# Delta keys computed from x as loaded: the modulation's scale in the weights, root and shift applied to the products

## Chip, cores and metric

The kernel runs on the 8 cores of one Trainium2 chip. Every core computes the 128 output rows of its own block and everything they depend on, without exchanging data with the others. The metric is the device time of the slowest core in microseconds.

## Reference, cut to what matters

```python
shift, scale, gate = split(silu(c) @ ada_w + ada_b, 3)
h = rms_norm(x, norm_g) * (1.0 + scale[:, None]) + shift[:, None]
p = h @ w_in          # attention q k v z, delta q k v z, beta/decay inputs, merge gates
qkv = causal_short_conv(concatenate([dn_q, dn_k, dn_v]), conv_w)      # four taps, then SiLU
qb, kb = l2_norm(qb), l2_norm(kb)
beta, log_decay = sigmoid(dn_b), -exp(dn_a_log) * softplus(dn_a + dn_dt_bias)
o_dn = gated_delta_rule(qb, kb, vb, beta, log_decay)                  # chunked
y = sigmoid(merge_sb) * (o_sb @ w_branch_sb) + sigmoid(merge_dn) * (o_dn @ w_branch_dn)
return x + gate[:, None] * (y @ w_out)
```

All sizes are SEQ = D_MODEL = 1024, float32. rms_norm divides a token's row by the root of its mean square.

## The kernel before, in words

**Layout.** x lies transposed in SBUF (`xt`): 8 tiles `kt` of 128 channels by 1024 tokens. Each float32 operand of a large product is split into a rounded high part and a low remainder (`hhi`/`hlo`, `w1hi`/`w1lo`, `w3hi`/`w3lo`, `kv_hi`/`kv_lo`), and `three` (L239 to L241) issues three matmuls for one product. ScalarE makes the high parts and copies out of PSUM, VectorE or GpSimd make the low parts. Each engine has its order written out by hand, and semaphores connect them.

**First stage, the delta keys.** ScalarE squares the tiles of x, VectorE adds the squares (`sqsum`), TensorE sums them over partitions with a matrix of ones, ScalarE takes the root by logarithm and exponential (`root`, two halves of 512 tokens), VectorE refines it (`refine`). The modulation of tile `kt` comes from its 1 MB tile `ada`: `modulation_rows` (16 short matmuls, L340), a copy to SBUF (L404), `modulation` (L347) and `factors` (L416, L417), which give the columns `shift` and `g1` (the latter with norm_g in it). VectorE multiplies x in place by `g1` and the root (L471), ScalarE adds the shift for `hhi` (L424), VectorE makes `hlo` (L477). TensorE then does the key units `u` (128 keys by 512 tokens, one PSUM bank each): for every `kt` the seven units 0, 2, 4, 6, 1, 3, 5, with rows and modulation of a later tile between them, and unit 7 alone at the end. ScalarE copies the eight banks to `dnT` (L1401).

**Second stage.** Eight `unit`s of 24 matmuls multiply `hhi`/`hlo` with the first group `kv` of 264 columns (attention keys, beta and decay inputs). Meanwhile VectorE runs four key convolutions (`conv`, L740 to L744), ScalarE their SiLU.

**Third stage.** It has 48 steps `s`, each a quarter of a `d_unit` (values and queries of the delta branch; unit `m` is s // 4, every third unit is half as wide). `BACK_AT`, `DECAY_AT` and `PROD_AT` say after which steps key rows are turned, decays are made and key products are taken; `CONV_AT`, `QCONV_AT` place convolutions on VectorE. `decayed` (L975) scales each product. SyncE issues the loads in one order of its own, each behind its wait. The part of that order which matters later is

```python
to_blocks(sp, 0)
load_w3(sp, 6)
to_blocks(sp, 1)      # 1 MB to DRAM, waits for the eighth `decayed`
spill(sp, 0)          # 1 MB to DRAM, waits for the scaled attention keys
load_w3(sp, 7)        # 512 KB, weights of the twelfth d_unit, steps 44 to 47
from_blocks(sp)
```

**Later stages.** Products with the second and third groups `kv`, between which VectorE solves the triangular blocks (`solve_blocks`, L1061, L1063), scales values (`scale_values`, L1026) at TensorE's value rows, then the scan over eight token blocks, the attention and the output.

## Time and profile before

| | us |
|---|---|
| Median of 3 runs | 444.46 (439.61, 444.46, 474.07) |
| Profiled execution, its own time | 438.65 |
| Its span (slowest of 8 cores; the others 435.0 to 436.4) | 436.9 |
| TensorE busy in the span | 402.1 (92%) |
| VectorE, ScalarE, GpSimd busy | 283.4, 183.5, 74.3 |
| Mean granted TensorE clock | 0.975 |

The span runs from the first to the last instruction of a core, and 1.75 us of the profiled time lie around it. The profiled execution is below all three runs, so it is compared with itself first. A busy share of 92% says little about a single stage.

### The profile page before, as it was taken

What the parts mean: (1) busy time and instruction counts of PE and PEld (TensorE: products, weight loads), DVE (VectorE), ACT (ScalarE), POOL (GpSimd) and SP (SyncE); (2) the same over time, 40 slices, a digit from 0 to 9 for tenths busy, and PEclk for the clock granted to TensorE, in tenths of its full rate; (3) what the DMA queues carried; (4) which work ended last, traced back from release to release, by engine and by line L of the source; (5) the groups of instructions that cost most, each with busy time, mean ns of one, the idle gap of its engine ahead of it and who ended that gap; (6) DMA issues with size and microseconds to landing.
All of it is one profiled execution on the core that took longest, in us unless ns stands there. A gap on an engine that the chain in (4) does not pass through costs nothing.

```text
span 436.9 us, 7890 instructions; the slowest of 8 cores (435.0 to 436.9 us)
## 1 busy us (share of the span) xinstructions
PE 402.1 (92%) x3318; PEld 360.5 (83%) x3318; DVE 283.4 (65%) x438; ACT 183.5 (42%) x350; POOL 74.3 (17%) x33
## 2 busy tenths in 40 slices
PE   5979999999999999899979999999979779995987
PEld 5956777899788988788879989999978678985975
DVE  1558534492629889999973723433588997999332
ACT  2474334453683543214312321413138865767010
POOL 0000000302656232204010710212153000000000
PEclk9999999999999999999999999999998888998999
DMA  7999730040211135674036325053285996758401
GB/s 178 344 292 315 254 100 2 1 146 0 98 49 50 61 133 186 188 243 156 2 98 157 49 98 194 2 163 127 98 287 196 296 289 235 255 201 278 182 0 48
DMA packets 26694, 66.06 MB, mean 151 GB/s; under 512 B 15650, under 2 KB 17698, under 8 KB 20516
## 3 DMA queue, kind: packets, MB, share of 16 engines
q1 hardware_dynamic: 26660, 65.57, 46.9%
q8 instruction: 26, 0.43, 0.4%
q14 instruction: 8, 0.07, 0.1%
HBM read 57.70 MB, written 7.87 MB: 150 GB/s over the span
## 4 chain that ended last, share of the span: by engine, by line
PE 58%; DVE 25%; issue 6%; ACT 5%; DMA 4%; SPq 1%; POOL 0%; DVEq 0%; ACTq 0%
PE psum L239 13%; PE psum L241 12%; PE psum L240 12%; DMA xt<-xT 4%; DVE blocks L1063 3%; PE psum L1994 3%; PE psum L247 3%; DVE cacc L744 3%; DVE stick L1832 3%; DVE outer L1061 2%; DVE own_lo L1664 2%; PE psum L1175 2%; PE psum L1197 2%; ACT own_hi L1656 1%; PE psum L340 1%
## 5 line engine op out<-in xcount | busy, mean ns | idle before, releaser
L239 PE MATMUL psum<-kv_hi,hhi 128*128 128x256 f32 (+1 forms) x256 | 77.3, 302 | 0.0
L240 PE MATMUL psum<-kv_lo,hhi 128*128 128x256 f32 (+1 forms) x256 | 72.8, 285 | 0.0
L241 PE MATMUL psum<-kv_hi,hlo 128*128 128x256 f32 (+1 forms) x256 | 72.8, 284 | 0.0
L239 PEld LDWEIGHTS psum<-kv_hi,hhi 128*128 128x128 f32 x256 | 49.0, 191 | 3.0 <-issue 2.5
L240 PEld LDWEIGHTS psum<-kv_lo,hhi 128*128 128x128 f32 x256 | 49.3, 192 | 0.0
L241 PEld LDWEIGHTS psum<-kv_hi,hlo 128*128 128x128 f32 x256 | 49.1, 192 | 0.0
L239 PE MATMUL psum<-own_hi,hhi 128*128 128x256 f32 x112 | 34.9, 312 | 4.4 <-issue 3.2
L744 DVE SCALAR_TENSOR_TENSOR cacc<-dnT,par,cacc 128x1023 f32<-128x1023 f32 (+2 forms) x24 | 36.5, 1519 | 0.8
L239 PE MATMUL psum<-hhi,w3hi 128*128 128x512 f32 (+1 forms) x96 | 35.1, 366 | 1.4 <-issue 1.4
L241 PE MATMUL psum<-hhi,w3lo 128*128 128x512 f32 (+1 forms) x96 | 34.0, 355 | 0.0
L240 PE MATMUL psum<-hlo,w3hi 128*128 128x512 f32 (+1 forms) x96 | 34.0, 355 | 0.0
L1664 DVE TENSOR_TENSOR own_lo<-own_raw,own_hi 128x2048 fp32r<-128x2048 f32 x14 | 31.7, 2284 | 3.0 <-ACT own_hi L1656 3.0
L240 PE MATMUL psum<-own_lo,hhi 128*128 128x256 f32 x112 | 33.0, 295 | 0.0
L241 PE MATMUL psum<-own_hi,hlo 128*128 128x256 f32 x112 | 32.9, 294 | 0.0
L588 POOL TENSOR_TENSOR kv_lo<-kv_raw,kv_hi 128x2048 fp32r<-128x2048 f32 (+1 forms) x3 | 14.1, 4694 | 94.0 <-ACT kv_hi L583 94.0
L1656 ACT CAST own_hi<-own_raw 128x2048 fp32r<-128x2048 f32 x15 | 28.7, 1915 | 2.3 <-DMA own_raw<-wown 2.3
L1664 POOL TENSOR_TENSOR own_lo<-own_raw,own_hi 128x2048 fp32r<-128x2048 f32 x4 | 18.3, 4573 | 59.9 <-ACT own_hi L1656 45.7
L239 PEld LDWEIGHTS psum<-own_hi,hhi 128*128 128x128 f32 x112 | 22.9, 205 | 6.5 <-issue 6.5
L691 POOL TENSOR_TENSOR w3lo<-w3raw,w3hi 128x1024 fp32r<-128x1024 f32 x8 | 19.9, 2488 | 48.9 <-ACT w3hi L687 48.9
L239 PE MATMUL psum<-hhi,w1hi 128*128 128x512 f32 x64 | 26.4, 413 | 1.5 <-DVE hlo L477 1.5
L329 PE MATMUL psum<-ident 128*128 128x128 f32 x172 | 21.3, 291 | 4.7 <-DMA ones<-const 4.7
L241 PE MATMUL psum<-hhi,w1lo 128*128 128x512 f32 x64 | 25.1, 392 | 0.0
(265 smaller groups left out, 899.1 us busy)
## 6 DMA issues: line engine op xcount, KB each, us to landing
own_raw<-wown SPq DMA_DIRECT2D x18, 1024.0 KB, 6.7
...
w3raw<-wdn SPq DMA_DIRECT2D x8, 512.0 KB, 5.2
...
adagb<-adag SPq DMA_DIRECT2D x8, 512.0 KB, 4.6
...
```

What stands on the lines that cost most here:

```text
L239: nc.tensor.matmul(out_, lh, rh, start=first, stop=False, skip_group_check=True)
L240: nc.tensor.matmul(out_, lh, rl, start=False, stop=False, skip_group_check=True)
L241: return nc.tensor.matmul(out_, ll, rh, start=False, stop=last, skip_group_check=True)
L247: return nc.tensor.transpose(out_.bitcast(F32R), in_, identr[:, :])
L329: nc.tensor.transpose(bank(0)[:, 0:P], ident[:, :], ident[:, :])
L588: subtract(kv_lo[c][:], kv_raw[c][:], cast(kv_hi[c][:]), ALU.subtract).then_inc(kv_split_lo, 1)
L691: nc.gpsimd.tensor_tensor(w3lo[i % 3][:], w3raw[i % 3][:], cast(w3hi[i % 3][:]), ALU.subtract).then_inc(w3_lo, 1)
L744: f = nc.vector.scalar_tensor_tensor(out=acc[:, j:], in0=raw[:, 0:S - j], scalar=tap(DNH + t, TAPS - 1 - j), in1=acc[:, j:], op0=ALU.mult, ...
L1063: ch(nc.vector.tensor_tensor(blocks[:, 0, 0:k, k + 1:32], blocks[:, 0, 0:k, k + 1:32], new, ALU.add))
L1656: copy(own_hi[slot(o)][:], own_raw[slot(o)][:]).then_inc(own_hi_ok[o % 2], 1)
L1664: subtract(own_lo[slot(o)][:], own_raw[slot(o)][:], cast(own_hi[slot(o)][:]), ALU.subtract).then_inc(own_lo_ok[o % 2], 1)
L1832: nc.vector.tensor_tensor_scan(s_, s_, floor[:][:, ::-1], 1.0, ALU.mult, ALU.max).then_inc(scan_ok, 1)
```

## The change

The first stage multiplies x as it was loaded. ScalarE rounds x itself for `hhi`, VectorE makes `hlo`. The column `g1` is multiplied into the key weights (`high_w`, `low_w`), whose tiles come one by one. The root multiplies the finished key products on VectorE as they leave PSUM (`scale_keys_raw`). The shift's part is a sum over the raw weights (`weight_sum`) that four small matmuls turn into a bias column per head (`kbias`), added by ScalarE (`add_bias`). After that the modulated h is still needed by all later products, so x is scaled and split a second time into the same `hhi` and `hlo`, each tile when the keys have read it. The loads are interleaved tile by tile in `LOAD_ORDER`, the sums of squares are made in four quarters between key products, the first `kv` group loads earlier and has its low part made by VectorE (not GpSimd), the first four units of the second stage run tile by tile, and the tables of the third stage's steps move. SyncE's order from the third stage on stays as it was. Some semaphores are dropped where another covers them.

```diff
--- before.py
+++ after.py
+        WARM, KEEP_WARM = 44, 18
         SAME = 8
-        AHEAD = 3
+        KEY_ORDER = (0, 2, 4, 6, 1, 3, 5, 7)
+        EARLY, LATE = KEY_ORDER[0:KT - 1], KEY_ORDER[KT - 1]
+        SUM_AT = {(4, 5): 0, (5, 0): 1, (5, 5): 2, (6, 0): 3}
+        LOAD_ORDER = ("x0", "a0", "w0", "x1", "a1", "w1", "x2", "a2", "w2", "x3", "x4", "a3", "w3", "x5", "x6", "a4", "w4",
+                      "x7", "a5", "w5", "a6", "w6", "kv", "w7", "a7")
...
+        def sum_quarter(pe, q):
+            if q % 2:
+                pe.wait_ge(sum_ok, 2 * q)
+            else:
+                pe.wait_ge(mod_ok, 6 + q // 2)
+            if q == 0:
+                pe.wait_ge(acc_ok, KT - 1)
+            nc.tensor.matmul(bank(7)[:, 256:512], ones[:], sqsum[:, QUARTER_S * q:QUARTER_S * q + QUARTER_S], start=True, stop=True,
+                             skip_group_check=True).then_inc(sum_ok, 1)
+        def key_part(u, kt):
+            ct, half = u // 2, u % 2
+            w = (t[:, kt, P * ct:P * ct + P] for t in (w1hi, w1lo))
+            x_ = (t[:, 4 * half:4 * half + 4, kt, :] for t in (hhi, hlo))
+            return three(bank(u), *w, *x_, kt == 0, kt == KT - 1)
...
+            for kt in range(KT - 1):
+                have_parts(pe, kt)
+                for i, u in enumerate(EARLY):
+                    if (kt, i) in SUM_AT:
+                        sum_quarter(pe, SUM_AT[kt, i])
+                    if i == 1:
+                        modulation_rows(pe, kt + 1)
+                    if i == 3:
+                        modulation(pe, kt + 1)
+                    key_part(u, kt)
             pe.wait_ge(mod_ok, KT)
-            for kt in range(KT):
-                t = key_part(FIRST, kt)
-            t.then_inc(k_mm, 1)
-        def keep_rows(eng, kt):
-            eng.wait_ge(row_mm, kt + 1)
-            if kt >= 2:
-                eng.wait_ge(mod_mm, kt - 1)
-            nc.scalar.copy(mrow[:, kt % 2], mod_bank(kt)[:, 0:256]).then_inc(row_ok, 1)
+            pe.wait_ge(sum_ok, 8)
+            for kt in range(KT - 1):
+                key_part(LATE, kt).then_inc(k_mm, 1)
+            have_parts(pe, KT - 1)
+            for i, u in enumerate(KEY_ORDER):
+                key_part(u, KT - 1).then_inc(k_mm, 1)
+                if i == 4:
+                    pe.wait_ge(kraw_ok, 1)
+                    for ct in range(DNH):
+                        t = nc.tensor.matmul(bias_cols(ct), wsum[:, P * ct:P * ct + P], ones[:, 0:1], start=True, stop=True,
+                                             skip_group_check=True)
+                    t.then_inc(bias_ok, 1)
...
+            def high_x(kt):
+                have_x(act, kt)
+                nc.scalar.copy(hhi[:, :, kt, :], tok(xt[:, kt])).then_inc(hf_ok, 1)
+                if kt >= 2:
+                    act.wait_ge(acc_ok, max(kt - 2, 1))
+                nc.scalar.activation(hst[:, kt % 2], xt[:, kt], ACT.Square).then_inc(sq_ok, 1)
...
+            def high_w(kt):
+                have_w1(act, kt)
                 act.wait_ge(mod_ok, kt + 1)
-                act.wait_ge(xg_ok, kt + 2 if kt else i + 1)
-                nc.scalar.activation(hhi[:, part, kt, :], tok(xt[:, kt])[:, part], ACT.Identity,
-                                     bias=shift[:, kt:kt + 1]).then_inc(hf_ok, 1)
+                nc.scalar.activation(w1hi[:, kt], w1raw[:, kt], ACT.Copy, scale=g1[:, kt:kt + 1]).then_inc(w1_hi, 1)
+            def chain(kt):
+                keep_rows(kt)
+                factors(kt)
+                high_w(kt)
...
+            def high_h(kt):
+                act.wait_ge(xg_ok, kt + 1)
+                act.wait_ge(k_mm, kt + 1 if kt < KT - 1 else LATE_MM + KT)
+                nc.scalar.activation(hhi[:, :, kt, :], tok(xt[:, kt]), ACT.Identity, bias=shift[:, kt:kt + 1]).then_inc(hf_ok, 1)
...
+            high_x(0)
+            chain(0)
+            high_x(1)
+            chain(1)
+            high_x(2)
+            chain(2)
+            high_x(3)
+            high_x(4)
+            chain(3)
+            high_x(5)
+            high_x(6)
+            chain(4)
+            high_x(7)
+            chain(5)
+            keep_sum(0)
+            keep_sum(1)
             root(0)
-            keep_rows(act, 0)
-            factors(0)
+            chain(6)
+            keep_sum(2)
+            keep_sum(3)
             root(1)
-            high_h(0, 0)
-            keep_rows(act, 1)
-            factors(1)
-            high_h(0, 1)
-            keep_rows(act, 2)
-            high_h(1)
-            factors(2)
-            high_w(1)
-            for kt in range(1, KT - 1):
-                high_h(kt + 1)
-                if kt + 2 < KT:
-                    keep_rows(act, kt + 2)
-                if kt == 2:
-                    high_w(2)
-                if kt + 2 < KT:
-                    factors(kt + 2)
+            keep_rows(7)
             split_hi_kv(act, 0)
+            factors(7)
+            high_w(7)
+            for kt in range(KT - 2):
+                high_h(kt)
+            act.wait_ge(bias_ok, BIAS_MM)
+            nc.scalar.copy(kbias[:], bank(0)[:, 384:384 + DNH * SAME:SAME]).then_inc(bias_ok, 1)
+            high_h(KT - 2)
+            high_h(KT - 1)
+            for ct in range(DNH):
+                add_bias(act, ct)
...
+            nc.scalar.activation(dnT[:, ct], dnT[:, ct], ACT.Identity, bias=kbias[:, ct:ct + 1]).then_inc(bias_ok, 1)
...
+            def low_x(kt):
+                dve.wait_ge(hf_ok, kt + 1)
+                nc.vector.tensor_tensor(hlo[:, :, kt, :], tok(xt[:, kt]), cast(hhi[:, :, kt, :]), ALU.subtract).then_inc(hlo_ok, 1)
...
+            def weight_sum(kt):
+                have_w1(dve, kt)
                 dve.wait_ge(mod_ok, kt + 1)
+                if kt:
+                    dve.wait_ge(w1_lo, 2 * kt)
+                    t = nc.vector.scalar_tensor_tensor(out=wsum[:], in0=w1raw[:, kt], scalar=shift[:, kt:kt + 1], in1=wsum[:],
+                                                       op0=ALU.mult, op1=ALU.add)
+                else:
+                    t = nc.vector.tensor_scalar(wsum[:], w1raw[:, kt], shift[:, kt:kt + 1], None, ALU.mult)
+                t.then_inc(w1_lo, 1)
+            def low_w(kt):
+                dve.wait_ge(w1_hi, kt + 1)
+                dve.wait_ge(w1_lo, 2 * kt + 1)
+                nc.vector.scalar_tensor_tensor(out=w1lo[:, kt], in0=w1raw[:, kt], scalar=g1[:, kt:kt + 1], in1=cast(w1hi[:, kt]),
+                                               op0=ALU.mult, op1=ALU.subtract).then_inc(w1_lo, 1)
...
+            def scale_keys_raw(n):
+                u = KEY_ORDER[n]
+                at = slice(HALF_S * (u % 2), HALF_S * (u % 2) + HALF_S)
+                dve.wait_ge(k_mm, LATE_MM + n + 1)
+                dve.wait_ge(rstd[u % 2], ROW)
+                nc.vector.tensor_tensor(dnT[:, u // 2, at], bank(u), rstd_row[:, at], ALU.mult).then_inc(kraw_ok, 1)
...
+            low_x(0)
+            weights(0)
+            low_x(1)
+            add_squares(1)
+            weights(1)
+            low_x(2)
+            add_squares(2)
+            weights(2)
+            for kt in (3, 4):
+                low_x(kt)
+                add_squares(kt)
+            weights(3)
+            for kt in (5, 6):
+                low_x(kt)
+                add_squares(kt)
+            weights(4)
+            low_x(7)
+            add_squares(7)
+            weights(5)
             refine(0)
-            scale_x(0, 0)
-            low_h(0, 0)
+            for kt in (0, 1):
+                scale_x(kt, slice(0, ST // 2))
+            weights(6)
+            for kt in (2, 3):
+                scale_x(kt, slice(0, ST // 2))
             refine(1)
-            scale_x(0, 1)
-            scale_x(1)
-            low_h(0, 1)
-            low_h(1)
-            low_w(1)
-            scale_x(2)
-            low_h(2)
-            for kt in range(AHEAD, KT):
+            for kt in range(4):
+                scale_x(kt, slice(ST // 2, ST))
+            split_lo_kv(dve, 0)
+            weights(7)
+            for kt in range(4, KT):
                 scale_x(kt)
+            for kt in range(4):
                 low_h(kt)
-                if kt == AHEAD:
-                    low_w(2)
-        def pool_start(pool):
-            split_lo_kv(pool, 0)
-        KEY_ORDER = (0, 2, 4, 6, 1, 3, 5, 7)
+            for n in range(4):
+                scale_keys_raw(n)
+            for kt in range(4, KT):
+                low_h(kt)
+            for n in range(4, KT):
+                scale_keys_raw(n)
...
-            subtract = nc.vector.tensor_tensor if c == 1 else nc.gpsimd.tensor_tensor
+            subtract = nc.vector.tensor_tensor if c < 2 else nc.gpsimd.tensor_tensor
...
-        BACK_AT = {1 + r: r for r in range(ST)}
-        DECAY_AT = {4 + 2 * r: r for r in range(ST)}
-        PROD_AT = {14 + 2 * r: r for r in range(ST)}
-        FIRST_CONV_AT = {8: 0, 9: 1, 10: 2, 15: 3}
-        CONV_AT = {31: DNH + 1, 37: DNH + 2, 44: DNH + 3}
+        LAST_KEY, AT_CUMULATE, AT_RSQRT_K, AT_NORMS = 5, 8, 18, 20
+        BACK_AT = {8 + r: r for r in range(ST)}
+        DECAY_AT = {11 + 2 * r: r for r in range(ST)}
+        PROD_AT = {21 + 2 * r: r for r in range(ST)}
+        FIRST_CONV_AT = {13: 0, 14: 1, 15: 2, 16: 3}
+        CONV_AT = {31: DNH + 1, 38: DNH + 2, 44: DNH + 3}
         QCONV_AT = {25: 0, 34: 1, 41: 2}
         W3_HI_AT = {2: 2, 12: 3, 17: 4, 25: 5, 29: 6, 38: 7}
         NZ = KT * (NU - ST)
         VALUE_AT = {72 + 4 * r: r for r in range(ST)}
         GATE_AT = {4 + 6 * i: i for i in range(D // P)}
-        SOLVE_FIRST = 6
-        SOLVE_AT = {2 * j: 30 - SOLVE_FIRST - j for j in range(30 - SOLVE_FIRST)}
+        SOLVE_AT = {j + j // 2: 30 - j for j in range(30)}
...
+            pe.wait_ge(bias_ok, BIAS)
+            for kt in range(KT):
+                pe.wait_ge(hlo_ok, KT + kt + 1)
+                for n in range(4):
+                    unit(pe, n, (kt,))
+            for n in range(4, ST):
                 unit(pe, n, range(KT))
...
         def act_middle(act):
-            for n, u in enumerate(KEY_ORDER):
-                act.wait_ge(k_mm, n + 1)
-                if n == KT - 1:
-                    silu(act, 0)
-                nc.scalar.copy(dnT[:, u // 2, 512 * (u % 2):512 * (u % 2) + 512], bank(u)).then_inc(kraw_ok, 1)
             for n in range(ST):
                 keep_unit(act, n)
-                if n in (0, 2):
-                    silu(act, n // 2 + 1)
-                if n in (3, 6):
-                    split_hi_w3(act, (3, 6).index(n))
-                if n == 4:
-                    silu(act, 3)
-            act.preload_act_table_set("natural_log_exp_and_others")
-            decays_exp(act)
+                if n in (4, 5):
+                    split_hi_w3(act, n - 4)
+                if n in (4, 6, 7):
+                    silu(act, (4, 6, 7).index(n))
             for s in range(NS):
-                if s == 2:
+                if s == AT_CUMULATE:
                     exp_cumulated(act)
                 if s % 4 == 3:
                     keep_d(act, s // 4)
+                if s == LAST_KEY:
+                    silu(act, 3)
+                    act.preload_act_table_set("natural_log_exp_and_others")
+                    decays_exp(act)
...
-                if s == 43:
-                    dve.wait_ge(g["bin"], 16 * 4)
-                    for j in range(SOLVE_FIRST):
-                        solve_blocks(dve, 30 - j)
```

## Rows read from the trace of the kernel before

**Rows 1.** Windows view by stage; columns: stretch, each engine's busy us (count), clock, DMA, GB/s
```profile
33.40:88.00 54.60, 54.56 (x317) 41.40 (x318) 29.56 (x28) 23.76 (x39) 4.74 (x1) 1.00 0.41 131
88.00:111.20 23.20, 23.20 (x194) 23.20 (x193) 13.14 (x13) 9.85 (x22) 3.79 (x2) 1.00 0.20 69
111.20:185.40 74.20, 72.15 (x416) 62.29 (x415) 59.86 (x101) 37.94 (x109) 30.38 (x17) 1.00 0.35 111
```

**Rows 2.** Timeline of the start; columns: start us, duration us, instruction, idle before it
```profile
9.61 2.01 ACT L441 ACTIVATE hst<-xt 128x1024 f32<-128x1024 f32 x2 [6.79 <-DMA xt<-xT]
...
27.38 1.07 PE L340 MATMUL psum<-ada,silu_c 128*32 128x256 f32 x16
...
29.74 0.34 ACT L417 ACTIVATE g<-psum,ab,par 128x1 f32<-128x1 f32 x1
...
33.44 0.47 PE L239 MATMUL psum<-hhi,w1hi 128*128 128x512 f32 x1 [1.53 <-DVE hlo L477]
```

**Rows 3.** Windows view of the first 40 us, ten at a time
```profile
0.00:10.00 10.00, 5.35 (x29) 5.35 (x30) 1.42 (x8) 1.88 (x3) 0.20 (x4) 1.00 0.70 168
10.00:20.00 10.00, 10.00 (x94) 10.00 (x93) 5.96 (x5) 5.63 (x6) 0.00 (x0) 1.00 0.99 326
20.00:30.00 10.00, 8.54 (x72) 6.41 (x70) 5.14 (x6) 5.56 (x10) 0.00 (x0) 1.00 1.00 333
30.00:40.00 10.00, 8.47 (x68) 6.04 (x67) 7.48 (x9) 6.67 (x14) 0.00 (x0) 1.00 1.00 292
```

**Rows 4.** Timeline of TensorE: two successive groups of modulation rows
```profile
41.32 1.07 PE L340 MATMUL psum<-ada,silu_c 128*32 128x256 f32 x16
...
47.81 1.07 PE L340 MATMUL psum<-ada,silu_c 128*32 128x256 f32 x16
```

**Rows 5.** Groups by form, VectorE, 33 to 60 us; after the bar busy us, mean ns
```profile
L471 DVE SCALAR_TENSOR_TENSOR xt<-xt,g,rstd_row 128x1024 f32<-128x1024 f32 x5 | 6.4, 1280 | 2.7 <-ACT g L417 2.7
...
L471 DVE SCALAR_TENSOR_TENSOR xt<-xt,g,rstd_row 128x512 f32<-128x512 f32 x1 | 0.8, 751 | 0.0
```

**Rows 6.** Timeline of ScalarE in the root, 27 to 29 us
```profile
27.92 0.63 ACT L433 ACTIVATE ysq<-rstd_row 128x512 f32<-128x512 f32 x1
```

**Rows 7.** Timeline of TensorE at its wait in the values' part, 227 us
```profile
227.09 0.54 PE L247 MATMUL psum<-identr,dnTr 128*128 128x128 f32 x4 [2.86 <-DVE dnT L1026]
```

**Rows 8.** Windows view of the microseconds after that wait
```profile
228.00:229.00 1.00, 1.00 (x7) 1.00 (x7) 0.35 (x1) 0.00 (x0) 0.00 (x0) 0.50 0.84 346
```

**Rows 9.** Timeline of VectorE and GpSimd, solving part, 200 us
```profile
200.84 4.78 POOL L588 TENSOR_TENSOR kv_lo<-kv_raw,kv_hi 128x2048 fp32r<-128x2048 f32 x1 [18.44 <-ACT kv_hi L583]
...
201.20 4.67 DVE L1063 TENSOR_TENSOR blocks<-blocks,outer 128x220 f32<-128x220 f32 x1
```

**Rows 10.** Timeline of VectorE, value and query stage, 153 to 178 us
```profile
153.07 1.12 DVE L975 SCALAR_TENSOR_TENSOR inv<-psum,c,inv 128x128 f32<-128x128 f32 x4 [1.20 <-PE psum L967]
...
166.13 4.49 DVE L674 TENSOR_TENSOR rowbuf<-rowbuf,rstd 128x1024 f32<-128x1024 f32 x2
...
170.55 2.28 DVE L588 TENSOR_TENSOR kv_lo<-kv_raw,kv_hi 128x2048 fp32r<-128x2048 f32 x1
...
173.75 3.92 DVE L744 SCALAR_TENSOR_TENSOR cacc<-dnT,par,cacc 128x1023 f32<-128x1023 f32 x3
```

**Rows 11.** Timeline of SyncE's queue at 170 us
```profile
170.66 0.33 SPq L635 DMA_DIRECT2D kv_scratch<-rowbuf  x1
171.03 0.43 SPq L683 DMA_DIRECT2D w3raw<-wdn  x1
```

**Rows 12.** DMA view, 168 to 186 us; KB each, median us from issue to landing
```profile
w3raw<-wdn SPq DMA_DIRECT2D x1, 512.0 KB, 6.7
```

**Rows 13.** Timeline of the last weight tile of that stage, 178 to 183 us
```profile
178.67 1.03 ACT L687 CAST w3hi<-w3raw 128x1024 fp32r<-128x1024 f32 x1
...
179.78 2.62 POOL L691 TENSOR_TENSOR w3lo<-w3raw,w3hi 128x1024 fp32r<-128x1024 f32 x1 [11.37 <-ACT w3hi L687]
...
182.50 0.36 PE L239 MATMUL psum<-hhi,w3hi 128*128 128x256 f32 x1 [1.35 <-issue]
```

242 lines of the change are left out of this document (105 added, 137 removed).

## The prediction

> **What bounds the kernel now.** I read the stages first, then the start, then each wait. By stage, TensorE is busy 54.56 of 54.6 us in the keys, all 23.2 us of the eight units and 72.15 of 74.2 us of the value and query stage [rows 1]. What nobody uses is the start: the first key matmul comes at 33.44 us [rows 2], because the keys wait for all of x, its squares, the root and the scaling. Until then the DMA engines are full (1.68, 3.26 and 3.33 MB in the first three tens of microseconds) [rows 3], and TensorE runs transposes to stay warm. From 33.4 us on TensorE is the bound, up to the third stage, whose last weight tile comes late (a wait of 1.35 us) [rows 13], and to the value rows, where it waits 2.86 us for VectorE [rows 7]. So a gain at the start lasts only if the other queues follow TensorE forward. VectorE and SyncE's queue are what I follow below. The profiled execution took 438.65 us, its span 436.9; all sums are made against 438.65. The runs' median, 444.46, is one of three values between 439.61 and 474.07, so I take the time after from the sum and not from that median. About 2% (8.8 us) is what a measurement of this kernel can tell from no change.
>
> **The start.** The change needs only x0, ada0 and w0 to begin. With the small loads that is 0.17 + 0.52 + 1.05 MB before ada0 is there, 1.75 MB. The first 1 MB pair of x tiles was used at 9.61 us [rows 2], and 1.68 MB had moved at 10 us [rows 3]; some later bytes always move early, so I put ada0 at 11.4 us. From the start of the modulation rows to the end of the factors take 2.7 us (27.38 to 30.08) [rows 2]; the high part of one weight tile is half of a 1.05 us split [rows 13], its low part 0.75 us [rows 5], handing over 0.3. Keys start at 11.4 + 4.3 = 15.7 us, 17.7 us earlier. The shorter warming (44 transposes) costs nothing, as TensorE waits for ada0 anyway.
>
> **The key stage on TensorE.** One tile with seven units and one group of rows takes 47.81 - 41.32 = 6.49 us [rows 4]. With 64 unit parts and six groups in 54.6 us [rows 1], a part costs 0.7 and a group 1.5 us. DMA must bring 1.84 MB per tile, 5.5 us at 333 GB/s or 6.3 at 292 [rows 3]: just below 6.49, so I let TensorE set the pace. Seven tiles are 45.4 us; four quarter sums, each 0.5 by a 512-column float32 sum of about 1 us halved, add 2.0; unit 7 of seven tiles 4.8, five units of the last tile 3.5. TensorE is there at 71.4 us. The added work of VectorE per tile (low part of x 1.28, squares 1.24, weight sum and low weight 0.75 each, about 3.9 us) and of ScalarE (about 3.5) hides under these 6.49 us; uncovered it would cost at most the excess over 6.49.
>
> **The new wait.** After the fifth unit of the last tile TensorE waits for the first scaled key (`kraw_ok` 1), to free the bank for the bias. VectorE reaches that key last in a long order. The fourth sum is ready at 15.7 + 6 x 6.49 + 2.0 = 56.6 us. Behind it come its copy 0.4, the root in three steps of 0.63 (1.9) [rows 6], the refinement 1.4, four second halves of x at 0.66 (0.75 each [rows 5], less 0.09 overlap) 2.7, the low part of kv, now on VectorE, 2.2 [rows 10], the last weight tile 1.45, four scalings and four low parts of h at 1.2 (1.28 [rows 5], overlapped) 9.6, and the key itself 0.7. The sum is 77.0 us. TensorE stands 5.6 us. After the 2.86 us wait of the trace [rows 7] the granted clock is at 0.50, its 1.2 GHz level, in three windows of one microsecond and part of two [rows 8], 3.2 us in all, which loses 1.6 us of work; I charge that here too. Bias matmuls and three last units take 2.4. Units start at 77.0 + 2.4 + 1.6 = 81.0 and, with 23.2 us [rows 1], the third stage starts at 104.2 us against 111.2. Of 17.7 us, 7.0 are left. VectorE goes on with the remaining low parts and keys until 86 us; the first units need them tile by tile and find them ready.
>
> **Convolutions beside GpSimd.** The key convolutions (4.85 us each: 0.17, 0.75 and 3.92 [rows 10]) now start at 86 us and not at 82, and the third waits for a SiLU placed behind the fifth unit. The splits of w3 and the key squares, 4.4 us of GpSimd, then lie beside the last two. While a 4.78 us GpSimd subtraction ran, a VectorE instruction that takes 0.4 us lasted 4.67 [rows 9]. The price on VectorE is therefore between 0 and 4.4 us; before TensorE asks for the decays there are about 2 us of slack. I charge 1.0, nearer the lower end, since the convolution steps run back to back and GpSimd must find a gap too.
>
> The Trainium skill, page SBUF — State Buffer, "Who interferes with whom", calls this an exclusive lock on the port pair that VectorE and GpSimd share: the engine that starts first keeps it for its whole instruction. By that rule the full 4.4 us would be paid and the time would be about 1.4 us more than my sum; the row agrees with it for one pair of instructions.
>
> **The third stage.** The steps of `PROD_AT` move back by seven, SyncE's order does not. Before, the fifth product's `decayed` started at 153.07 [rows 10], 41.9 us into the stage, after step 22. Now it comes after step 29, seven steps later: six of 1.37 us (six matmuls of 0.228) and one half one, 9.0 us, so at 50.9. Then VectorE has, one behind the other: this `decayed` 1.1, the norm of the attention keys 1.1, their scaling 4.4, the low part of the next kv 2.2, a `decayed` 1.1, a whole convolution 4.85, a `decayed` 1.1, a query convolution 1.7, the eighth `decayed` 1.1 [all rows 10 but the small ones]. That is 18.6 us, until 69.5. SyncE may then store the products, then the scaled keys, and only then load w3 tile 7: 0.7 us later, at 70.2. Before it was 171.03 - 111.2 = 59.8 [rows 11]. That load took 6.7 us [rows 12] with 1 MB of stores issued just ahead; now 2 MB are ahead, 3.5 us more at 300 GB/s [rows 3], so 10.2 us (bounds 6.7 and 12). With ScalarE's split 1.05 and GpSimd's 2.5 [rows 13] TensorE gets it at 84.0 us, where it got it at 182.5 - 111.2 = 71.3 before. That is 12.7 us lost, plus 1.6 for the clock: 14.3.
>
> **What is given back.** At the end of the third stage TensorE is at -7.0 + 1.0 + 14.3 = +8.3 us. VectorE is not later: behind the late tile it needs the last value convolution, one query convolution and 26 us of solving, then about 6 of small work, and so reaches the first value scaling at 228 us or before, while TensorE comes to the value rows at 232. The 2.86 us wait [rows 7] and its clock loss 1.6 vanish, 4.5 in all. Everything behind waits for events and moves along. Sum: 438.65 + 8.3 - 4.5 = 442.4, taken as 442. Its own range by the bounds (load 6.7 to 12 us, GpSimd 0 to 4.4, start 1.5 us either way) is 437 to 447.
>
> **Rivals.**
> (1) *The last w3 tile is in time.* If VectorE reaches the eighth `decayed` right behind its product (step 35, 60 us) and the load again takes 6.7, the tile is ready near 71 us, as now. Then -7.0 + 1.0 + 1.0 (small waits on products) - 4.5 gives 429. For it: TensorE was fully busy there before, with VectorE also loaded. Against it: the 18.6 us are listed work in program order. It decides by how much of them is done when the product comes.
> (2) *DMA starves the start.* The last ada tile is the end of 15.9 MB; 4.9 MB move in 20 us [rows 3]. At 292 GB/s the rest ends at 57.7, about where TensorE asks for it. Below 240 GB/s it ends after 66 us, past all slack, and 5 of the 7 us gained are gone: 447.4 and more, slower by over 2%; at 225 it is 450. For it: smaller transfers (256 and 512 KB) and all cores loading at once. Against it: both full windows stand at 292 and more.
> (3) *The loads overlap freely.* If the stores ahead don't delay tile 7 at all, it lands 3.5 us earlier: 439.
>
> **Chances.** Forecast 0.5, rival 1 0.18, rival 2 0.15, rival 3 0.17. A fifth of rival 2 and most of the rest stay inside 2%; an over-long stall adds a little to the slow side: faster 0.2, same 0.58, slower 0.22. The range 430 to 451 leaves out the outer half of rival 1 and the far end of rival 2.
>
> **What the changed profile would show.** First key matmul near 15.7 us; 6.5 us per tile; a TensorE wait of 5 to 6 us before the bias with the clock at half behind it; third stage from about 104 us; w3 tile 7 issued about 70 us into it, and a TensorE wait of some 12 us before its last quarter; no wait at the value rows. The prediction is wrong if that long wait isn't there, or if the first 55 us run at the pace of the loads.

## The result and the profile after

The changed kernel takes 461.2 us (median of 8 runs, 459.5 to 479.03) where the kernel before, run beside it, takes 444.86 us (median of 8, 439.33 to 474.07). The ratio is 1.051, with a 95% interval of 1.047 to 1.056: slower by five per cent. The ratio is that of the executions in which the two dies kept within 1% of each other, while the two medians are of all executions, and the profiled one of the changed kernel (461.69 us) is not among the former: its cores 0 to 3 ran longer, at a lower clock. The forecast was 442, its range 430 to 451.

First the view by core, with the span and the mean granted clock of TensorE.

```profile
core 0: 458.5 us, clock 0.898
core 1: 459.9 us, clock 0.897
...
core 3: 455.9 us, clock 0.902
core 4: 444.7 us, clock 0.962
core 5: 448.8 us, clock 0.951
...
core 7: 453.0 us, clock 0.942
```

The slowest core sets the time. Core 4 shows what the change does to the order of the work at its mildest; cores 5 to 7 have the same waits, a little later (448.8 to 454.3 us). Cores 0 to 3 show something more. The next fence is core 4 by stage (columns as in [rows 1]): the seven first key tiles, the rest of the keys, the units, the value and query stage.

```profile
15.60:63.00 47.40, 43.38 (x275) 31.13 (x276) 29.40 (x32) 27.02 (x48) 0.00 (x0) 1.00 0.84 262
63.00:86.40 23.40, 17.33 (x74) 14.21 (x73) 22.80 (x24) 11.34 (x14) 0.00 (x0) 0.85 0.00 0
86.40:110.30 23.90, 23.90 (x196) 23.82 (x195) 18.31 (x20) 13.36 (x24) 5.94 (x3) 1.00 0.19 67
110.30:199.60 89.30, 75.06 (x416) 64.44 (x416) 72.03 (x118) 42.18 (x113) 30.69 (x16) 0.94 0.30 95
```

The rows of the kernel before are of its core 2, which comes to the keys last of the eight (33.44 us, the others 32.05 to 33.09). Core 4 must be held against core 4, whose two places in the kernel before are

```profile
32.05 0.47 PE L239 MATMUL psum<-hhi,w1hi 128*128 128x512 f32 x1 [1.53 <-DVE hlo L477]
...
109.79 0.40 PE L239 MATMUL psum<-hhi,w3hi 128*128 128x512 f32 x1
```

So the keys start 16.4 us earlier there, and the third stage 0.3 us later (110.13 us). It is later on every one of the eight cores, by 0.3 to 4.5 us: the whole gain is lost before that stage. The stage then lasts 89.3 us instead of 74.2. The timeline of TensorE on core 4 has the places, with the wait and its releaser in brackets at the end.

```profile
15.62 0.47 PE L240 MATMUL psum<-hhi,w1hi 128*128 128x512 f32 x1 [0.22 <-issue]
30.41 1.07 PE L346 MATMUL psum<-ada,silu_c 128*32 128x256 f32 x16 [0.92 <-DMA ada<-ada]
38.42 1.07 PE L346 MATMUL psum<-ada,silu_c 128*32 128x256 f32 x16 [1.50 <-DMA ada<-ada]
46.06 1.07 PE L346 MATMUL psum<-ada,silu_c 128*32 128x256 f32 x16 [1.08 <-DMA ada<-ada]
...
81.62 1.87 PE L405 MATMUL psum<-ones,wsum 128*128 128x1 f32 x8 [6.07 <-DVE dnT L573]
...
86.85 0.28 PE L240 MATMUL psum<-kv_hi,hhi 128*128 128x264 f32 x1
...
194.59 0.55 PE L240 MATMUL psum<-hhi,w3hi 128*128 128x256 f32 x1 [10.18 <-issue]
```

Three waits for transfers at the start, 3.5 us together; 6.07 us ahead of the bias; 10.18 us ahead of the last quarter of the third stage. That last one is put down to "issue", but the queues name it. The rows are SyncE's second store of products, the store of the keys, and then w3 tile 7 (to compare with [rows 11]); the fence behind them is that load's row in the DMA view.

```profile
181.67 0.33 SPq L1122 DMA_DIRECT2D m_scratch<-inv  x1
182.04 0.43 SPq L723 DMA_DIRECT2D kv_scratch<-rowbuf  x1
182.52 0.92 SPq L771 DMA_DIRECT2D w3raw<-wdn  x1
```

```profile
w3raw<-wdn SPq DMA_DIRECT2D x1, 512.0 KB, 8.5
```

The load goes out 72.2 us into the stage (59.8 before) and takes 8.5 us (6.7 in [rows 12]). The wait at the value rows [rows 7] is gone.

The something more is in the clock. The page of core 1 has it in one line, forty slices of 11.5 us, and the windows of the same core show its size (the clock is the column behind GpSimd's).

```profile
PEclk9999999788888888857888999999998978998899
```

```profile
75.00:80.00 5.00, 2.50 (x12) 1.72 (x10) 5.00 (x5) 1.89 (x2) 0.00 (x0) 1.00 0.00 0
80.00:90.00 10.00, 6.43 (x26) 5.67 (x27) 8.89 (x10) 2.03 (x3) 0.00 (x0) 0.66 0.00 0
...
89.00:92.00 3.00, 3.00 (x27) 3.00 (x26) 1.62 (x2) 1.15 (x1) 0.00 (x0) 1.00 0.15 14
92.00:95.00 3.00, 3.00 (x25) 3.00 (x25) 2.93 (x7) 2.65 (x3) 0.00 (x0) 0.86 0.93 355
95.00:150.00 55.00, 55.00 (x316) 49.95 (x316) 38.31 (x44) 31.21 (x108) 23.50 (x12) 0.81 0.14 48
150.00:200.00 50.00, 43.45 (x221) 38.27 (x219) 38.30 (x80) 18.60 (x23) 11.21 (x6) 0.80 0.35 102
```

Behind the wait ahead of the bias the clock is first at its 1.2 GHz level, as it is on core 4. It comes back to 1.00, on all cores. But on cores 0 to 3 it falls again 4 to 6 us later, to 0.81 (at 92.8 us on core 1, 9 us behind the end of the wait), and stays there for some 164 us, until 255 to 257 us; it is lower still behind the wait at 200 us. In the kernel before all eight cores have 1.00 from 60 to 220 us. Cores 4 to 7 are at 1.00 from 100 to 120 us and mostly behind it (cores 6 and 7 go to 0.81 at 422 us), and end 1.6 to 15.2 us ahead of cores 0 to 3 (455.9 to 459.9).

### The profile page after: what moved, and what is told of

It is laid out like the page before. It is cut to its first block, busy times and chain, and to the rows that moved or that the text cites. A ratio compares the mean times of both kernels' runs of the same rounds, so it can differ in the third digit from the quotient of the medians.

```text
span 459.9 us, 7789 instructions; the slowest of 8 cores (444.7 to 459.9 us)
## 1 busy us (share of the span) xinstructions
PE 413.0 (90%) x3220; PEld 370.1 (80%) x3220; DVE 302.1 (66%) x470; ACT 195.6 (43%) x364; POOL 72.3 (16%) x32
## 4 chain that ended last, share of the span: by engine, by line
PE 63%; DVE 14%; DMA 10%; issue 6%; ACT 4%; SPq 2%; DVEq 0%; ACTq 0%
PE psum L240 15%; PE psum L241 13%; PE psum L242 13%; DMA xt<-xT 4%; DMA ada<-ada 4%; PE psum L248 3%; PE psum L2077 3%; DVE stick L1915 2%; DMA w3raw<-wdn 2%; DVE own_lo L1747 2%; PE psum L1262 2%; PE psum L1284 2%; ACT own_hi L1739 1%; PE psum L1298 1%; PE psum L1055 1%
## 5 line engine op out<-in xcount | busy, mean ns | idle before, releaser
L240 PE MATMUL psum<-kv_hi,hhi 128*128 128x256 f32 (+1 forms) x256 | 79.9, 312 | 0.0
L241 PE MATMUL psum<-kv_lo,hhi 128*128 128x256 f32 (+1 forms) x256 | 75.4, 294 | 0.0
L240 PEld LDWEIGHTS psum<-kv_hi,hhi 128*128 128x128 f32 x256 | 52.6, 205 | 3.5 <-issue 3.0
L241 PEld LDWEIGHTS psum<-kv_lo,hhi 128*128 128x128 f32 x256 | 52.9, 207 | 0.0
L242 PEld LDWEIGHTS psum<-kv_hi,hlo 128*128 128x128 f32 x256 | 52.7, 206 | 0.0
L240 PE MATMUL psum<-hhi,w3hi 128*128 128x512 f32 (+1 forms) x96 | 39.7, 413 | 9.5 <-issue 9.5
L241 PE MATMUL psum<-hlo,w3hi 128*128 128x512 f32 (+1 forms) x96 | 38.3, 399 | 0.0
L242 PE MATMUL psum<-hhi,w3lo 128*128 128x512 f32 (+1 forms) x96 | 38.2, 398 | 0.0
L240 PEld LDWEIGHTS psum<-hhi,w3hi 128*128 128x128 f32 x96 | 21.8, 227 | 12.5 <-issue 10.0
L241 PE MATMUL psum<-hlo,w1hi 128*128 128x512 f32 x64 | 25.5, 398 | 0.0
```

What stands on the lines that cost most here:

```text
L240: nc.tensor.matmul(out_, lh, rh, start=first, stop=False, skip_group_check=True)
L241: nc.tensor.matmul(out_, lh, rl, start=False, stop=False, skip_group_check=True)
L242: return nc.tensor.matmul(out_, ll, rh, start=False, stop=last, skip_group_check=True)
```

## The experiments

All are ratios to the kernel before, run beside on the same chip; runs on different chips meet in their ratios only. Three theories stood at the start. **A**: the late w3 tile costs what TensorE's wait for it shows. **B**: a wait of all cores at once, with the restart behind it, sets off the long stretch at 0.81. **C**: the denser work of the changed kernel does, whatever the wait. Three more came later. **D** (from e5 on): the loads queued behind the second store are late by VectorE's lateness. **E**: VectorE is now the engine that sets the pace. **F**: the later tables of the third stage make the second store late.

**e1: the late tile's load moved ahead of the second store.**

```diff
             load_w3(sp, 6)
+            load_w3(sp, 7)
             to_blocks(sp, 1)
             spill(sp, 0)
-            load_w3(sp, 7)
```

> The changed kernel, with the load of w3 tile 7 issued ahead of the second store of the products and the store of the scaled keys. Theory A (the late tile costs the third stage its 10 us wait and the half clock behind it): the tile is issued as soon as the eighth d_unit is done, TensorE no longer waits before its last quarter, and the span falls by 8 to 12 us. Theory B (most of the loss is the granted clock of 0.81 over 90 to 250 us on the cores of a die, set off by the wait before the bias): the clock stays 0.81 there, mean about 0.90, and the kernel is still slower than before by 2 to 3%. If the clock's drop came from the later stall, it would be gone here and the time near 440.

Measured: 461.05 us, ratio 1.043 (1.035 to 1.052), all eight cores at a mean clock of about 0.90. The waits of TensorE, longest ones of core 1 (total, times, longest us):

```profile
PE psum L877 <- DMA adagb<-adag: 9.4, 1, 9.4
PE psum L405 <- DVE dnT L573: 6.1, 1, 6.1
```

The wait for w3 is gone, and one as long for the next tile in the same queue, gate tile 0, has come in its place: it also stands behind the second store. So moving one load is worth little, and A's 8 to 12 us missed. The place that matters is the queue behind the store, which is where D came from.

**e2: no wait ahead of the bias.** VectorE makes the first low halves and the first scaled key ahead of the four scalings of x; the work is the same.

```diff
             weights(7)
-            for kt in range(4, KT):
-                scale_x(kt)
-            for kt in range(4):
-                low_h(kt)
-            for n in range(4):
+            low_h(0)
+            low_h(1)
+            scale_keys_raw(0)
+            scale_x(4)
+            low_h(2)
+            for n in range(1, 4):
                 scale_keys_raw(n)
+            scale_x(5)
+            low_h(3)
...
```

> The changed kernel, with VectorE's order at the end of the key stage changed: two low parts of h, then the first scaled key, then the other scalings of x, low parts and keys in turn. The wait of 6 us before the bias should be under 1 us. Theory B (this wait and the restart of all cores behind it sets off the 0.81): the clock stays at 1.00 from 75 to 185 us, the time falls by 15 us or more, to about 443. Theory C (the 0.81 comes from dense work of all cores at that time whatever stood before it): the clock is 0.81 from about 85 us on as before, and the time falls by 5 to 7 us only.

Measured: 450.41 us, ratio 1.018 (1.007 to 1.029), spans 442.4 to 447.3, mean clocks 0.957 to 0.965. Core 1, windows:

```profile
60.00:100.00 40.00, 39.84 (x229) 31.92 (x230) 36.95 (x42) 20.27 (x30) 0.00 (x0) 1.00 0.15 40
100.00:150.00 50.00, 47.89 (x289) 42.65 (x288) 36.34 (x45) 31.37 (x103) 27.74 (x14) 0.97 0.17 54
```

The order of one engine's instructions took 3.3 points off the ratio, more than C allowed and less than B had it. On core 1 a stretch that TensorE fills to 39.84 of 40 us keeps 1.00, and no core goes to 0.81 in this execution (four of the other seven have 0.83 between 80 and 90 us, a half clock of some 3 us); that speaks against C. But a wait of 2.5 us for the bias copy was left, and in two of the five executions two and six cores had a mean clock of 0.89 to 0.90, at 467 and 468 us. The edit makes the low clock rarer; it does not rule it out.

**e3: both.** e1 and e2 together.

> Both of these edits together. Theory B: both dies at 1.00 through the third stage, neither wait, time 430 to 434, faster than the kernel before by 1 to 2%. Theory C: the clock stays at 0.81 over the third stage and the time is about 443 to 446.

Measured: 455.12 us (448.08 to 460.57 in 6 runs), ratio 1.017 (1.008 to 1.026), no better than e2 and far from B's 430 to 434: the wait for gate tile 0 is 9.0 us on core 0, and cores 2 and 3 had a mean clock of 0.90 or 0.91 in three of the six executions.

**e4: the wait put into the kernel before.** Nothing of the change; TensorE is held ahead of the last key unit by five VectorE instructions whose result nobody uses.

```diff
             pe.wait_ge(mod_ok, KT)
+            pe.wait_ge(pause, 1)
...
+            dve.wait_ge(k_mm, KT - 1)
+            for i in range(5):
+                t = nc.vector.scalar_tensor_tensor(out=hst[:, 0], in0=hst[:, 0], scalar=0.5, in1=hst[:, 1], op0=ALU.mult, op1=ALU.add)
...
+            t.then_inc(pause, 1)
```

> The kernel before, with TensorE held for some 6.5 us ahead of the last key unit until VectorE has done five added instructions on a scratch tile (nothing else changes). Theory B (a wait of all cores and their restart at once sets off the 0.81): a half clock for about 3 us, then 0.81 on at least one die until the scan, time 455 or more against 440. Theory C (pause only costs its length and the half clock): 440 + 6.5 + 1.6 = 448, clock 1.00 again after 3 us.

Measured: 458.71 us, ratio 1.039 (1.029 to 1.049). The wait of core 2, and then windows of cores 2 and 0:

```profile
PE psum L239 <- DVE hst L539: 6.4, 1, 6.4
```

```profile
80.00:90.00 10.00, 3.55 (x13) 2.60 (x13) 7.74 (x8) 2.35 (x4) 0.09 (x1) 0.74 0.00 1
...
100.00:150.00 50.00, 50.00 (x304) 45.87 (x303) 24.70 (x35) 24.96 (x101) 20.40 (x12) 0.81 0.17 55
```

```profile
100.00:150.00 50.00, 49.31 (x329) 44.51 (x328) 28.07 (x40) 26.39 (x103) 22.38 (x13) 1.00 0.18 56
```

Cores 2, 3, 6 and 7 go to 0.81 and end at 452.6 to 458.5 us; cores 0, 1, 4 and 5 return to 1.00 and end at 444.9 to 448.6. A wait at this place is enough to set it off, in a kernel without any of the change: some pair of cores was at a mean clock of 0.91 or less in all four executions of e4, and in one of the seven of the kernel before beside them. Cores without the long stretch end 8 to 13 us later than the 435 to 437 of the kernel before (the wait and the half clock behind it), cores with it up to 10 us more than that. On the four cores the clock is back at 1.00 for 2 to 7 us and falls to 0.81 at 97 to 98 us, 9 us behind the end of the wait on core 2. B is borne out for this place; whether it matters that all cores wait at once, no run tests.

**e7: a shorter wait in the kernel before.** As e4 with two instructions instead of five.

> The kernel before with the pause ahead of the last key unit cut to two added instructions, some 2.6 us in place of 6.4. Theory B in its plain form (a wait of all cores and the restart behind it sets off the 0.81): it depends on the wait being long enough for the half clock. After 2.6 us I expect a half clock on some cores only and no lasting 0.81: 443 to 446. If any wait there does it, 0.81 stands until the scan on some cores and the time is over 452.

Measured: 444.0 us, ratio 1.008 (1.003 to 1.012). The wait is 2.7 us, all cores have mean clocks of 0.965 or more, and none stays at 0.81. In one of the eleven executions cores 6 and 7 had a mean clock of 0.91.

**e8: the wait in the changed kernel filled.** Nine 512-column matmuls with weights of zero, into the accumulation of the eighth key unit, which they leave as it is.

```diff
                 if i == 4:
+                    for _ in range(9):
+                        nc.tensor.matmul(bank(7), state[:, 0, :], sqsum[:, 0:512], start=False, stop=False, skip_group_check=True)
                     pe.wait_ge(kraw_ok, 1)
```

> The changed kernel, where TensorE fills its wait before the bias with nine matmuls with weights of zero that add nothing to the last key unit. VectorE's order, and so the time at which the units start, stays as it was. Theory B (idle TensorE and the restart cause the 0.81): the clock stays at 1.00 through 75 to 185 us and the time falls by about 13 to 16 us to 445 to 448, though no wait for VectorE is removed. Theory C (dense work at that time): the clock drops to 0.81 anyway and the time stays at 458 to 461.

Measured: 450.34, 451.06, 465.29 and 466.78 us, too few for an interval. In the profiled execution (450.34) mean clocks are 0.961 to 0.966, spans 443.8 to 448.3 us, and no core shows the long stretch. The scaled key comes no earlier here than in the changed kernel; only TensorE's idleness is gone. Against the changed kernel's 459.9 that is worth some 10 us, and nearly all of it is the long stretch: the cores of the changed kernel without it end at the same time as these (cores 4 and 5, 444.7 and 448.8; cores 6 and 7, at 0.81 from 422 us on, at 454.3 and 453.0). B's 445 to 448 us was a little too low. C, with TensorE denser still, had 0.81 here; with e4, which has none of the denser work, this decides against C as the cause. It is not a sure repair, since in the two slower of the four executions one pair of cores had a mean clock of 0.90.

**e5: both, and gate tile 0 ahead of the second store.** e3, and:

```diff
             load_w3(sp, 7)
+            load_adag(sp, 0)
             to_blocks(sp, 1)
             spill(sp, 0)
             from_blocks(sp)
-            load_adag(sp, 0)
             load_adag(sp, 1)
```

> The kernel with both edits, and the first gate tile (adag 0) loaded ahead of the second store of the products too. In the run with both edits TensorE waited 9 us for that tile at the start of the fourth stage. Theory D (every load that stands behind the second store of the products in SyncE's queue is late by the lag of VectorE): this wait goes, nothing of that length takes its place, and the time falls from 449 to 438 to 442. If instead VectorE itself is late at the value rows, a wait there of 5 us or more takes its place and the time stays at 445 or more.

Measured: 445.22 us, ratio 1.008 (1.002 to 1.013), the nearest to the kernel before without leaving work out. The waits that the kernel before does not have, core 4:

```profile
PE psum L883 <- DMA adagb<-adag: 5.0, 1, 5.0
...
PE psum L964 <- DVE ldec L952: 2.6, 1, 2.6
PE psum L240 <- ACT kbias L491: 2.5, 1, 2.5
...
PE psum L346 <- DMA ada<-ada: 1.7, 3, 0.7
```

The gate tile that is waited for is now the second one, so D's 438 to 442 us missed: something as long did take its place. From 5.1 per cent slower to 0.8: one engine's order of instructions and two places in a queue made most of the loss. It did not become a gain, and the next runs ask why.

**e6: products and tile ahead of the scaling of the keys.** e5, with VectorE's Newton step, key scaling and kv split at step 36 instead of 29, convolutions at 37, 40 and 44, the split of w3 tile 7 at 37.

> As the run before it, and VectorE takes the norm and scaling of the attention keys, the low part of the next kv and the first whole value convolution only after the eighth scaled product (steps 36 and 37 in place of 29 and 31); ScalarE splits w3 tile 7 one step earlier. The eighth scaled product should come about 10 us earlier. Theory D: little is left to gain by it, 1 to 3 us below the run before, 435 to 440, that is equal to or up to 1% faster than the kernel before. If the backlog of VectorE was the limit, more than 4 us.

Measured: 449.1 us, ratio 1.013 (1.002 to 1.024). The second store goes out at 174.5 us (181.0 in e5), no gate tile is waited for as long as in e5, but a wait of 3.9 us at the value rows is back (`dnT`, the one of [rows 7]). D's 435 to 440 us missed too. Cores 0 and 1 show the long stretch at 0.81 (mean clock 0.911), though their longest wait near 80 us is the 2.5 us one for the bias copy, and though their clock had not fallen to the half behind it. Core 0:

```profile
76.00:87.00 11.00, 8.47 (x61) 7.71 (x61) 11.00 (x12) 4.37 (x5) 0.00 (x0) 1.00 0.48 144
87.00:100.00 13.00, 13.00 (x97) 12.93 (x97) 12.72 (x16) 8.43 (x17) 1.38 (x1) 0.81 0.00 0
```

So a short wait can go before it too, at times, and the half clock is no part of what sets it off.

**e9: the bias copy one high half earlier.** e5, and ScalarE's 141 ns copy stands ahead of the sixth high half.

> The changed kernel with both repairs (VectorE's order, transfers of w3 tile 7 and gate tile 0 ahead of the second store), and ScalarE's 141-ns copy of the key bias moved one transcription earlier, ahead of the sixth high half instead of behind it. In the version without this move TensorE is done with the raw keys at 77.6 us, the bias matmuls are done at 75.4, and the copy runs at 80.0, behind a high half that waits 3.0 us for VectorE; TensorE waits 2.5 us (all cores at once) and then runs some 4 us at half clock. Theory B (a common wait and restart is what costs clock): the wait falls to nothing or under 1 us, the half-clock stretch goes with it, time 2.5 + 2 = 4 us less than 443.3, some 439 to 440, ratio to the kernel before 0.997 to 1.002, granted clock of every core 0.97 or more. Rival (the wait only moves): TensorE catches up with the next high or low halves that VectorE and ScalarE owe (hlo tile 0 to 2), waits there as long, the clock falls as before, 443 +- 1, ratio 1.007.

Measured: 446.44 us, ratio 1.014 (1.008 to 1.019). Theory B's sum for it (0.997 to 1.002) missed. The wait is gone, TensorE has 1.00 from 60 to 90 us and starts the third stage at 105.8 us on core 4, 4.0 earlier than the same core of the kernel before; but the next waits took all of it. Core 4:

```profile
PE psum L884 <- DMA adagb<-adag: 8.0, 2, 7.5
...
PE psum L965 <- DVE ldec L953: 3.2, 1, 3.2
PE psum L240 <- ACT rowbuf L722: 3.0, 1, 3.0
```

**e10 and e11: two other places in the queue.** e9 with gate tile 1 ahead of the reading of the blocks, and e9 with the value weights' load behind the last key tiles.

> As e9, and the load of gate tile 1 stands ahead of the reading of the blocks instead of behind it in SyncE's queue. TensorE waited 5.0 us for that tile at 195.2 in the version without; the four transfers ahead of it take the queue 3.9 us. If that wait is only the queue's order, it goes down to some 1 us and the time is 2 to 4 us below e9, some 436, ratio 0.99. Rival: the tile's buffer comes free only when the decays have been read, SyncE waits for that and holds the reading of the blocks back, whose reader is late instead: as e9 or up to 4 us over it.

> As e9, and the 1 MB of value weights is loaded behind the last tiles of modulation and key weights instead of ahead of them. If the last key tiles wait for transfers (1 to 2 us of the 3.5 us of waits at the start), this gives back up to 1 us: ratio 0.002 below e9. Rival: the value weights' high part (ScalarE, 2 us) then comes later than the seventh tile's rows need ScalarE, and pushes the last key weights: 1 to 3 us over e9.

Measured: 1.018 (1.012 to 1.025) and 1.017 (1.010 to 1.023). Neither helps. In e10 the wait moved on to the gate tile behind it, 8.1 us at 203.9 us.

**e12, e13: VectorE relieved, in either kernel.** In e12 (on e5) and e13 (on the kernel before) the three tap additions of the third and fourth key convolution are left out, six instructions, 7.8 us; the output lacks these taps.

```diff
-                    link(dve, dve_chain, nc.vector.tensor_scalar(acc, raw, tap(DNH + t, TAPS - 1), None, ALU.mult))
+                    first = nc.vector.tensor_scalar(acc, raw, tap(DNH + t, TAPS - 1), None, ALU.mult)
+                    if t in (2, 3):
+                        first.then_inc(conv_ok, 1)
+                        return
...
```

> The changed kernel with both repairs and gate tile 0 early (445.22 us in its own job, ratio 1.0077), leaving out the three tap additions of the third and fourth key convolution (7.8 us of VectorE, and output that lacks these taps). Theory E (VectorE sets the pace from 64 us to the decays, so that what TensorE gained at the start waits for it): the decays come 8 us or more earlier, TensorE's wait for them (2.6 us), a part of the half clock behind it, and the gate tile's wait become smaller; the time falls 5 to 8 us, some 436 to 439, ratio 0.985 to 0.995. Rival (VectorE's lateness costs only that 2.6-us wait, and the rest is transfers): 443, ratio 1.000 to 1.005.

> The kernel before, leaving out the same six tap additions. VectorE waits 10.35 us there ahead of the decays, for the last unit's copy. Theory E: no difference (ratio 0.997 to 1.003), since VectorE has that slack. Rival (these taps cost either kernel the same): ratio 0.985 to 0.99.

Measured: e12 1.009 (1.003 to 1.014), e13 1.001 (0.994 to 1.008). The kernel before has room, as its timeline of VectorE says (core 4): 10 us idle ahead of the decays.

```profile
110.46 0.52 DVE L847 TENSOR_SCALAR tmpa<-ba 128x32 f32<-128x32 f32 x1 [10.35 <-ACT rowbuf L627]
```

In e12 the wait for the decays vanished, as E said, and the time stayed, as E did not. Core 4:

```profile
PE psum L887 <- DMA adagb<-adag: 6.3, 1, 6.3
```

The gate tile took up what was gained (6.3 us, where it was 5.0 in e5), since its place in the queue is behind a store that goes out when the tables say: at 163.1 us in the kernel before, 181.0 in e5, 177.6 in e12 (all core 4).

**e14: decays ahead of the fourth convolution.** e5, nothing left out. ScalarE's exponentials for the decays move up as well, ahead of its fourth SiLU; the cut shows VectorE's part.

```diff
-            for t in range(DNH):
+            for t in range(DNH - 1):
                 conv(dve, t)
             decays_in(dve)
+            conv(dve, DNH - 1)
...
```

> As e5 (ratio 1.0077), with VectorE's decays ahead of the fourth key convolution, and ScalarE's part of them ahead of the fourth SiLU (one more pair of table loads, 2.6 us of ScalarE). Nothing is left out. Theory E: the decays come some 5 us earlier, at 113 to 114 us as in the kernel before, TensorE's 2.6-us wait for them and its half clock go, the fourth key block is read by TensorE only from step 8 on: 440 to 442, ratio 1.000 to 1.004. Rival: the turning of the keys into rows waits for the fourth convolution instead, by the same time: no difference to e5.

Measured: 1.025 (1.016 to 1.035). VectorE starts its part earlier, but TensorE then waits for the fourth key block instead, 6.9 us on core 4:

```profile
PE psum L248 <- ACT dnT L847: 6.9, 1, 6.9
```

The rival's place, at a higher price than it gave. VectorE owes both, and the order only chooses which is late.

This wait also says something about the clock. All eight cores have it at once, 6.9 to 7.8 us long and ended between 125 and 130 us, longer than the wait of e4. Core 4:

```profile
130.00:140.00 10.00, 10.00 (x60) 8.52 (x60) 3.74 (x3) 8.67 (x49) 4.88 (x3) 0.96 0.18 55
140.00:160.00 20.00, 18.78 (x108) 16.09 (x107) 17.77 (x29) 13.08 (x25) 10.72 (x7) 1.00 0.09 27
```

The half clock follows, and no core goes to 0.81. The same holds for the waits of 9.6 to 11.7 us that all cores of e2 and e8 have ahead of the last quarter of the third stage, between 181 and 198 us. So a long wait of all cores does not set it off everywhere; what the place near 80 us adds is not shown.

**e15, e16: tables three steps earlier.** e5 and e12 with the sums of the decays at step 5, keys turned from 5, decays from 8, products from 18.

```diff
-        LAST_KEY, AT_CUMULATE, AT_RSQRT_K, AT_NORMS = 5, 8, 18, 20
-        BACK_AT = {8 + r: r for r in range(ST)}
-        DECAY_AT = {11 + 2 * r: r for r in range(ST)}
-        PROD_AT = {21 + 2 * r: r for r in range(ST)}
+        LAST_KEY, AT_CUMULATE, AT_RSQRT_K, AT_NORMS = 4, 5, 15, 17
+        BACK_AT = {5 + r: r for r in range(ST)}
+        DECAY_AT = {8 + 2 * r: r for r in range(ST)}
+        PROD_AT = {18 + 2 * r: r for r in range(ST)}
...
```

> As e5 (ratio 1.0077), with the tables of the third stage three steps (4.1 us of TensorE) earlier: sums of the decays at step 5, keys turned from 5, decays from 8, products from 18. Nothing is left out. Theory F (products late in the tables make the second store late, at 181 us against 163 in the kernel before, and with it gate tile 1): the second store goes out 4 us earlier, the gate wait of 5 to 6 us falls by that, and as TensorE asks for the decays three steps earlier while VectorE has them no earlier, the wait there grows from 2.6 to some 6 us: together the same time as e5, ratio 1.005 to 1.010, possibly with a longer stretch at half clock behind the new wait. Rival (the tables alone were too late, VectorE has the decays in time): ratio 0.995 to 1.000.

> As e15, and leaving out the three tap additions of the third and fourth key convolution (7.8 us of VectorE; output lacks these taps); e12 with later tables had ratio 1.0088. Theory F with E (VectorE's decays and the tables together hold back what the start gained): with decays 4 us earlier TensorE waits at most 2 us for them, the second store is 4 to 6 us earlier than in e12, the gate wait falls to 1 or 2 us: ratio 0.993 to 1.000. Rival (the gate tile is late for another cause): 1.008 as e12.

Measured: e15 1.016 (1.013 to 1.018), e16 1.004 (1.001 to 1.006). The two waits of e15 on core 4, and of e16:

```profile
PE psum L964 <- DVE ldec L952: 6.0, 1, 6.0
...
PE psum L883 <- DMA adagb<-adag: 3.4, 2, 2.7
```

```profile
PE psum L887 <- DMA adagb<-adag: 3.9, 2, 2.9
...
PE psum L968 <- DVE ldec L956: 2.2, 1, 2.2
```

In e15 the wait for the decays grew from 2.6 to 6.0 us, as expected to the tenth, while that for the gate tile fell from 5.0 to 3.4. The ratio was above what either theory had (1.005 to 1.010 and less). In e16, with VectorE relieved, both waits are short and the ratio is half a point below e12, but the two intervals overlap, so that earlier tables help once VectorE is not late is likely and not shown. It is still not below the kernel before, and my range for it (0.993 to 1.000) was too hopeful. The traces of E's and F's runs fit a chain from VectorE to the store to the loads behind it; eased one at a time (e12, e15) its links gave nothing, and what keeps e16 from a gain stays open.

## Why the prediction was wrong

The forecast of "no change, 442" fell out of its range at 461. Step by step, on core 4 unless said otherwise.

**The start** was right: first key matmul at 15.62 us (15.7 forecast; 16.2 to 17.5 on the other cores), and TensorE stood 0.22 us ahead of it, so the shorter warming cost nothing.

**The key stage** was too short by 4 us. "I let TensorE set the pace" failed in part: three groups of modulation rows waited for their transfers, 3.5 us in all, a mild form of rival 2. The DMA engines moved 266 to 320 GB/s in each ten microseconds from 20 to 50 us, with the margin of 6.49 over 6.3 us that I had called just below. The last copy of a sum began at 60.9 us instead of 56.6.

**The new wait** was right in place and size: 6.07 us, forecast 5.6, at the place named and with the releaser named, 4.6 us late by the step above. The first unit began at 86.85 us (81.0 forecast): from the end of the wait to it were 5.2 us instead of 2.4 + 1.6, so the half clock cost 2.8 and not 1.6. The nine matmuls of the three last key units ran nearly all at it (0.63 us each from 83.9 to 85.6 us, 0.39 at 86.4).

**The third stage's start** therefore came 0.3 us later than on core 4 of the kernel before, instead of 7.0 earlier. 1.4 us of this is the forecast's own base: it measured the start at core 2, the last of the eight.

**Convolutions beside GpSimd** were charged 1.0 of 0 to 4.4. In the changed kernel the third convolution waited 3.85 us for its SiLU, which the sum had at nothing, and its three taps took 7.45 us instead of 3.92, with 6.2 us of GpSimd work beside them. So about 3.5 us were paid on VectorE, nearer the upper bound, and TensorE waited 1.4 us for the decays. The lock that the prediction quoted from the Trainium skill (SBUF — State Buffer, "Who interferes with whom") came closer than my 1.0: with 4.4 us by the rule, 3.5 by the rows.

**The late tile** was right in its mechanism, and its terms nearly add up: issue at 72.2 us of the stage (70.2), landing 8.5 us (10.2), TensorE's wait 10.2 us, length of the stage 89.3 us against 74.2 + 14.3 + 1.0 = 89.5 forecast. That the sum is so close is partly luck: the load went out 2.0 us later than forecast and landed 1.7 us faster. The stage ends 15.6 us later than on core 4 before instead of 8.3, and the 7.3 between is the start that was lost. The wait at the value rows went as forecast. Core 4's span grew by 9.7 us, forecast 3.8. Had all cores been like it, the time would have been 444.7 and the 1.8 around the span, 446.5, inside the range; had they been like cores 5 to 7, 451 to 456, at its upper end or past it. The waits explain that much and no more. Of the 23.0 us by which the span of the slowest core grew (436.9 to 459.9), about half is there without the long stretch at 0.81 (e8's slowest core, 448.3), and about half, 11.6 us, is the stretch.

**What was missed**, the step that failed, is the clock. I charged the wait ahead of the bias with half clock for 3.2 us, from [rows 8], and took it that the clock then returns, because it did so behind the one long wait that I had read. [rows 8] is of a wait in a later part; behind a wait of 6 us at 80 us, with the units and the whole third stage to follow, the clock came back for a few microseconds and then went to 0.81 for 160. It is the largest term missed, 10 to 12 us by e8, and no rival had it. e4 puts it into the kernel before, e2 and e8 take it out of the changed one, in their profiled executions.

The Trainium skill has such a state (TensorE: Matmul & The Clock Gate, Part 1, "Seeing it yourself"): a peak-current limiter that takes a whole die to 13/16 of the clock, 0.81, within 5 to 20 us of a third core of the die starting dense matmuls. The size agrees with the 0.81 here, and so does the delay, if it is counted from the end of the wait (6 to 11 us, cores 0 and 1 of the changed kernel, core 2 of e4, core 0 of e6). The condition does not, as measured: the kernel before has eight dense cores at 1.00 from 60 to 220 us, and in e4 and e6 it was pairs of cores, not a die.

**Where the 16.4 us of core 4 went**: 3.5 into the waits for transfers, 6.1 into the wait ahead of the bias, 2.8 into the half clock behind it, and 4.3 into TensorE's added work (four sums of squares, the bias) and small waits; together 0.3 more than was gained. The third stage then loses 15.1, most of it at w3 tile 7. Repairing the long waits did not turn this into a gain in any run, and VectorE is at least part of the reason. From 64 to 120 us it is busy 49.75 us (31.24 in the kernel before, both core 4), with a pause of 3.85 us for the SiLU, and the decays that TensorE asks for were later in every changed version that leaves nothing out (VectorE's first step behind ScalarE's exponentials began on core 4 at 118 to 124 us, at about 115 in e14, and at 114 in the kernel before). I had asked which wait comes last and had not asked whether any order of VectorE's could let TensorE keep a gain. No order tried could: in e9 the third stage starts 4.0 us earlier on core 4, and the end is no earlier. That VectorE alone holds it back is not shown, as e12 relieved it and won nothing.

Open is why one short wait (e6) was followed by 0.81 and another (e7) was not, why the long waits later in the kernel (e2, e8, e14) were not, and what selects the cores.
